# The output product of a memory attention as seven block products in two halves, with the residual and the next FFN's input put together half by half

## The chip, the cores and the metric

The kernel runs on one core of a Trainium2 chip. The time is the device time of one launch in microseconds (us); the number quoted for a kernel is the median of several launches. Within a launch the engines run at the same time and wait for each other through semaphores: TensorE (PE, matrix products), VectorE (DVE), ScalarE (ACT), GpSimd (POOL), and SyncE (SP), which here starts the weight loads.

## The reference, cut to what matters

The reference is two stacked models of two layers each, in float32, on 256 tokens of width 1024. The change lies in each of the two layers of the first model, where the memory attention ends and the second FFN begins:

```python
def memory_cross_attention(h, mem_n, w_q, w_kv, w_o):
    q = (h @ w_q).reshape(b, s, N_CA_HEADS, CA_HEAD_DIM)          # 4 heads of 128
    k, v = jnp.split((mem_n @ w_kv).reshape(...), 2, axis=2)
    p = jax.nn.softmax(einsum('bshd,bmhd->bhsm', q, k) * 128 ** -0.5)
    o = einsum('bhsm,bmhd->bshd', p, v).reshape(b, s, 512)
    return o @ w_o                                                 # 512 x 1024
...
x = x + memory_cross_attention(rms_norm(x, ca_norm[l]), rms_norm(mem, mem_norm[l]), ...)
x = x + 0.5 * swiglu(rms_norm(x, ffn2_norm[l]), ffn2_w_gu[l], ffn2_w_down[l])
```

## The kernel before

Everything is kept transposed: the residual `xT` is 8 chunks of 128 channels by 256 tokens. Weights come from HBM into a ring of four slots of 1 MB (`ring`, `Loader` on SP); a slot is loaded again when the products that read it are done. The order of the work on each engine is the order of the code in that engine's block; the counters `n(...)` only give each wait its value.

Most matrix products are done as seven block products in place of eight (a Strassen-Winograd scheme). The scheme needs four sums of weight blocks, which DVE makes for each ring slot (`make_sums`: four `tensor_tensor` of 128x512 at L2407, in a fixed sequence of slots, counted by `sums_made`), and four sums of the moving operand's blocks (`turn_x`, `turn_h`). PE waits for `sums_made` before it starts a slot's products.

Down projections of the FFNs do this with `down_s` (L1159): the 1024 output channels are done in two halves, the first in banks 0 to 3 and the second in banks 4 to 7. Each half ends with four counts of `acc_done`. After it comes `boundary_s` (L2694) on DVE: `half(p)` puts the residual of half `p` together out of the seven products (a copy, two adds, nine `scalar_tensor_tensor`), `gained_half` multiplies by the gain of the next norm into `xg`, and with `turn=True` four `turn_x` steps follow. Between half 0 and half 1 it makes the weight sums for the other passes.

The output product of the memory attention is not done so. `memory()` on PE transposes the softmax (L1457), weighs the values (L1467, one head a bank) and then runs `down(coT, CA_H, ...)` (L788): 4 chunks of `coT` times 8 column tiles, 256 tokens wide, so 32 plain products in banks 4 to 7. `coT` is copied out of PSUM on DVE by `outputs` (L2963). `boundary("add", ...)` (L2442) then adds each bank of 2 chunks to `xT` in one `scalar_tensor_tensor` of 128x512 (L2410), makes `xg` and the turned sums, and `first_products` (L1055) starts the next FFN's first tile from `xg` in the order in which the chunks come.

The next FFN is `ffn_s(sums_free=True)`: its first two weight sums are made at the end of `memory()` on DVE. On ACT, `ffn_s` copies four of each tile's products out of PSUM into `topw` or `dmask` (L1919) and computes `silu` of the tile before (L1903) ahead of the third copy.

The functions that the change touches:

Of the kernel before, what the change touches and what calls it, by code (L numbers as in the profile page):

```python
# [8 lines left out]
ALU = mybir.AluOpType  # L9
# [3 lines left out]
P = 128  # L13
D = 1024
S = 256
# [156 lines left out]
def build(nc, io, out, plan, found):  # L172
# [3 lines left out]
    with ctx:  # L176
# [40 lines left out]
        class Carve:  # L217
# [3 lines left out]
            def __call__(self, *dims):  # L221
# [36 lines left out]
        cqT, ckT, cv, coT = ca(CA_H, S), ca(CA_H, S), ca(T, CA_W), ca(CA_H, S)  # L258
        value_parts = [ca(3, P) for _ in range(2)]
        ca = Carve(arena)  # L260
        xbc, scm = ca(8, S), ca(6, S)
# [80 lines left out]
               "sums_made", "pair_read", "pair_staged", "product_done", "snapped", "t_ready", "tg_ready", "turn_done", "turn_kept",  # L342
               "halves_turned", "turned_used", "keys_turned", "keys_doubled", "kv_doubled",
               "rstd2_done", "value_kept", "value_added",
# [86 lines left out]


        PASS = ((0,), (1, 2), (3, 4), (5, 6), (7, 8), (9, 10))

# [153 lines left out]
        def _(sp):  # L588
# [18 lines left out]
            for l in range(DEPTH):  # L607
# [34 lines left out]
                for j in range(2):  # L642
                    ld.cols(io["ca_w_kv"], l, [(0, CA_W + 2 * P * j, 2 * P)], ("product_done", 7))
                ld.down(io["ca_w_o"], l, CA_W)
                ld.ffn_s(io["ffn2_w_gu"], io["ffn2_w_down"], l)
# [52 lines left out]
        def _(pe):  # L698
# [459 lines left out]

            def down_s(passes, first_banks, second_banks=None, all_gu=None, short=False):  # L1159


                tg0, pairs_ = n.value("tg_ready"), passes[-1][-1] + 1
                for half in range(2):
                    if half == 0:
                        first_banks()
                    elif second_banks:
                        second_banks()
                    for js in passes:
                        slots.next(4 if short and js == passes[-1] else 2)
                        a11, a12, a21, a22 = blocks_down(slots.r, len(js))  # L1170
                        i = len(sum_slots)
                        s1, s2, s3, s4 = sums_of(i, S, len(js), sums_in[0])
                        pe.wait_ge(sem["sums_made"], 2 * i + 2)
                        if half == 0:
                            pe.wait_ge(sem["tg_ready"], tg0 + js[-1] + 1)
                        stat = dict(P1=a11, P2=a12, P3=s4, P4=a22, P5=s1, P6=s2, P7=s3)

                        def product(name, where_, part, k):
                            j = js[k]
                            moving = dict(P1=guT[:, 2 * j, 0:P], P2=guT[:, 2 * j + 1, 0:P], P3=guT[:, 2 * j + 1, P:S],  # L1180
                                          P4=Tg[:, j, 3, :], P5=Tg[:, j, 0, :], P6=Tg[:, j, 1, :], P7=Tg[:, j, 2, :])[name]
                            for m in range(2):
                                mm = pe.matmul(bank[4 * half + where_][:, S * part + P * m:S * part + P * (m + 1)],  # L1183
                                               stat[name][:, k, P * m:P * (m + 1)], moving,
                                               start=(j == 0 and part == 0 and m == 0), stop=(j == pairs_ - 1),
                                               skip_group_check=True)
                            return mm

                        if js != passes[-1]:
                            for k in range(len(js)):  # L1190
                                for name, where_, part in DOWN_P:
                                    mm = product(name, where_, part, k)
                            mm.then_inc(sem["down_used"], 1)
                            done = ("down_used", n("down_used"))
                        else:
                            if half == 0 and all_gu:
                                all_gu()
                            for name, where_, part in DOWN_P:
                                for k in range(len(js)):
                                    mm = product(name, where_, part, k)  # L1200
                                if part or name == "P2":
                                    mm.then_inc(sem["acc_done"], 1)
                            done = ("acc_done", n("acc_done", 4))
                        sum_slots.append((slots.loaded, done, (slots.r, len(js), sums_in[0])))
                n("tg_ready", pairs_)

# [185 lines left out]
            def memory():  # L1392
# [333 lines left out]
        def _(act):  # L1726
# [173 lines left out]
            def ffn_s(between=None, early=EARLY_S):  # L1900
# [10 lines left out]
                for f in range(early, N_F):  # L1911
# [137 lines left out]
            for l in range(DEPTH):  # L2049
# [63 lines left out]
                turned(cpT, range(CA_H), T * S)  # L2113
                norm()
                ffn_s()
# [282 lines left out]
        def _(v):  # L2398
# [294 lines left out]

            def boundary_s(kind, gained, scale, rope=False, last_products=None, turn=False):  # L2694

# [50 lines left out]

                for i in range(2, len(PASS) + 2):
                    make_sums()
# [4 lines left out]
                half(0)  # L2753
                make_sums()
                gained_half(0)
# [403 lines left out]
            def memory():  # L3159
# [40 lines left out]
                for j in range(2):  # L3200
# [253 lines left out]
            for l in range(DEPTH):  # L3454
# [62 lines left out]
```

## Time and profile before

| | before |
|---|---|
| median of 3 runs | 2165.32 us (2164.54 to 2165.49) |
| the profiled execution, its own time | 2165.22 us |
| its span (first to last instruction) | 2163.3 us |
| PE busy, share of the span | 2153.2 us, 100% |
| DVE busy | 1525.2 us, 71% |
| ACT busy | 597.2 us, 28% |
| mean granted TensorE clock | 0.999 of full speed |

In the timeline rows below the columns are: start in us from the span's start, duration in us, engine, line of the kernel before, operation, output<-inputs by name, shape, and the number of merged records. In brackets stands how long the engine sat idle before the row, and what it waited for. One float32 product of the code appears as two matmul records. The duration of a merged PE row is modelled past its end by some tenths; the distance from one start to the next is the true pace.

### The profile page before, as it was taken

To read this page: it belongs to the slowest core of one execution; us is meant where nothing else is said; L and a number is where in the kernel's file an instruction comes from. 1 tells how busy PE (TensorE), PEld (TensorE's weight loads), DVE (VectorE), ACT (ScalarE), POOL (GpSimd) and SP (SyncE) were. 2 spreads that over 40 slices of the span, in tenths; PEclk is the share of its full clock that TensorE was granted. 3 is DMA by queue.
4 is the path that set the end of the run, shared out by engine and by line. 5 is a ranking of instruction groups with operands and counts; after the bars stand their busy time and mean duration, and the time that the engine had idled before them with its cause. 6 is when DMAs were issued, how large, how long until landed. Compare 5 with 4: busy or idle time off the path is not lost.

```text
span 2163.3 us, 44071 instructions
## 1 busy us (share of the span) xinstructions
PE 2153.2 (100%) x17524; PEld 2071.3 (96%) x17524; DVE 1525.2 (71%) x3182; ACT 597.2 (28%) x1610; POOL 464.0 (21%) x652
## 2 busy tenths in 40 slices
PE   9999999999999999999999999999999999999998
PEld 8999999899999999999998999999989999889998
DVE  6775856787776677668477777765758774768775
ACT  2210233512221022004433222201425520434530
POOL 1210003600222022100153002211214431313440
PEclk9999999999999999999999999999999999999999
DMA  9556654443754566556544445555636646637653
GB/s 255 163 162 180 166 143 127 135 144 117 190 164 156 173 172 171 162 168 164 147 118 126 167 132 163 165 179 142 180 100 174 174 157 168 175 98 180 163 165 109
DMA packets 571605, 340.40 MB, mean 157 GB/s; under 512 B 45332, under 2 KB 567432, under 8 KB 571400
## 3 DMA queue, kind: packets, MB, share of 16 engines
q1 hardware_dynamic: 566736, 335.46, 55.0%
q8 instruction: 139, 2.28, 0.5%
q10 hardware_dynamic: 4392, 1.08, 0.2%
q0 software_dynamic: 272, 1.05, 0.1%
q14 instruction: 66, 0.54, 0.1%
HBM read 336.49 MB, written 1.05 MB: 156 GB/s over the span
## 4 chain that ended last, share of the span: by engine, by line
PE 85%; issue 8%; POOLq 3%; POOL 2%; DVE 2%; ACT 0%; DVEq 0%; ACTq 0%
PE bank L1105 40%; PE bank L1183 16%; PE bank L719 7%; PE bank L788 4%; PE bank L728 3%; PE bank L905 3%; PE bank L1381 2%; PE bank L1348 1%; PE bank L1341 1%; PE bank L1055 1%; POOLq L2312 1%; POOL arena L2314 1%; PE bank L1230 1%; DVE arena L2410 1%; PE bank L1530 1%
## 5 line engine op out<-in xcount | busy, mean ns | idle before, releaser
L1105 PE MATMUL bank<-work,arena 128*128 128x128 f32 x3096 | 388.1, 275 | 0.9 <-ACT topw L1919 0.9
L1105 PEld LDWEIGHTS bank<-work,arena 128*128 128x128 f32 x3096 | 366.5, 192 | 1.3 <-ACT topw L1919 1.3
L2407 DVE TENSOR_TENSOR arena<-ring 128x512 f32<-128x512 f32 (+1 forms) x424 | 282.2, 707 | 91.1 <-PE bank L1183 73.0
L1183 PE MATMUL bank<-gates,arena 128*128 128x128 f32 x1584 | 216.1, 275 | 0.0
L1183 PEld LDWEIGHTS bank<-gates,arena 128*128 128x128 f32 x1584 | 196.2, 192 | 0.0
L1105 PE MATMUL bank<-hT,ring 128*128 128x128 f32 x1392 | 183.9, 275 | 0.0
L1105 PEld LDWEIGHTS bank<-hT,ring 128*128 128x128 f32 x1392 | 169.6, 192 | 0.5 <-DVE work L2407 0.2
L1105 PE MATMUL bank<-work,ring 128*128 128x128 f32 x1264 | 166.3, 275 | 0.0
L2173 POOL TENSOR_TENSOR small<-small 128x2 f32<-128x2 f32 x17 | 13.4, 788 | 707.3 <-DVE small L2404 685.0
L2407 DVE TENSOR_TENSOR arena<-arena,ring 128x512 f32<-128x512 f32 (+1 forms) x212 | 146.7, 692 | 20.0 <-issue 0.4
L2407 DVE TENSOR_TENSOR arena<-ring,arena 128x512 f32<-128x512 f32 (+1 forms) x212 | 145.8, 688 | 15.7
L1105 PEld LDWEIGHTS bank<-work,ring 128*128 128x128 f32 x1264 | 153.5, 192 | 0.0
L1740 ACT ACTIVATE hT<-xT 128x512 f32<-128x512 f32 x48 | 30.0, 628 | 433.2 <-DVE xT L2410 406.8
L1183 PE MATMUL bank<-work,ring 128*128 128x128 f32 x1056 | 139.2, 275 | 0.0
L1105 PE MATMUL bank<-xg,ring 128*128 128x128 f32 x1008 | 133.1, 275 | 0.0
L1183 PEld LDWEIGHTS bank<-work,ring 128*128 128x128 f32 x1056 | 128.3, 192 | 0.5 <-DVE arena L2407 0.5
L1105 PEld LDWEIGHTS bank<-xg,ring 128*128 128x128 f32 x1008 | 122.7, 192 | 0.0
L719 PE MATMUL bank<-hT,ring 128*128 128x256 f32 x544 | 121.0, 381 | 0.0
L719 PEld LDWEIGHTS bank<-hT,ring 128*128 128x128 f32 x544 | 102.3, 190 | 15.7 <-issue 1.7
L2272 POOL TENSOR_TENSOR e<-e,rbc 128x256 f32<-128x256 f32 x66 | 53.4, 809 | 286.2 <-ACT e L1903 286.2
L719 PE MATMUL bank<-xg,ring 128*128 128x256 f32 x480 | 107.5, 380 | 0.0
L1919 ACT ACTIVATE topw<-bank 128x128 f32<-128x128 f32 x172 | 47.6, 277 | 208.2 <-PE bank L1105 208.2
(487 smaller groups left out, 3992.1 us busy)
## 6 DMA issues: line engine op xcount, KB each, us to landing
ring<-in_ffn_w_gu SPq DMA_DIRECT2D x174, 512.0 KB, 5.2
ring<-in_w_in SPq DMA_DIRECT2D x126, 512.0 KB, 5.1
ring<-in_ffn_w_down SPq DMA_DIRECT2D x112, 512.0 KB, 4.5
ring<-in_ffn_w_up SPq DMA_DIRECT2D x84, 512.0 KB, 5.3
ring<-in_w_out SPq DMA_DIRECT2D x16, 1024.0 KB, 5.1
ring<-in_ca_w_kv SPq DMA_DIRECT2D x8, 1024.0 KB, 5.2
ring<-in_ffn_w_down SPq DMA_DIRECT2D x24, 256.0 KB, 2.9
ring<-in_w_in SPq DMA_DIRECT2D x20, 256.0 KB, 4.1
```

Source lines behind the costliest of these rows:

```text
L719: mm = pe.matmul(b[0:width, 0:S], view[:, c, a:a + width], src[:, c, :], start=(k == 0), stop=(k == C - 1))
L728: mm = pe.matmul(b[:, 0:width], src[:, c, t * P:(t + 1) * P], view[:, c, 0:width], start=(c == 0), stop=(c == C - 1))
L788: return pe.matmul(acc(m), view[0:r, k % 2, m * P:(m + 1) * P], self.src[0:r, self.order[k], :], start=(k == 0 and m % 2 == 0), stop=(k == ...
L905: mm = pe.matmul(out_, a[:, c, :], b_[:, c, :], start=(c == 0), stop=(c == 3))
L1055: mm = pe.matmul(out_, a[:, c, :], b_[:, c, :], start=(start and c == cs[0]), stop=(stop and c == cs[-1]), skip_group_check=True)
L1105: mm = pe.matmul(out_, a[:, c, :], b_[:, c, :], start=(start and c == 0), stop=(c == 3), skip_group_check=True)
L1183: mm = pe.matmul(bank[4 * half + where_][:, S * part + P * m:S * part + P * (m + 1)], stat[name][:, k, P * m:P * (m + 1)], moving, start=( ...
L1381: mm = pe.matmul(out_, a[:, c, :], b_[:, c, :], start=(snap == 0 and c == 0), stop=(c == 3), skip_group_check=True)
L1740: ins = act.activation(hT[:, 2 * k:2 * k + 2, :], xT[:, 2 * k:2 * k + 2, :], ACT.Square)
L1919: act.activation(keep[:, k, :], src, ACT.Copy).then_inc(sem["snapped"], 1)
L2272: pool.tensor_tensor(g, g, rbc[:, :], ALU.mult).then_inc(sem["gate_spread"], 1)
L2407: return v.tensor_tensor(out_, a, b, op)
```

## The change

Seen from the engines:

- PE: the 32 plain products of `down` become `down_s` over the two chunk pairs of `coT`, in one pass a half: per half 7 block products of 2 chunk pairs and 2 column tiles, 28 products of 128 tokens, 56 in all. In the first half pair 0 comes first with all seven, then pair 1. The first product waits for the copies of `coT`, the second for `co_turned`. The values are weighed in banks 4 to 7.
- DVE: two `make_sums` for the two slots of `ca_w_o` are added in `memory()`, one before the softmax's division and one before the copies of `coT`; behind each pair of copies four `tensor_tensor` of 128x128 make the block sums `Tc`. `boundary` is replaced by `boundary_s(..., ahead=True)`, which makes no weight sums of its own.
- ACT: two of the gain products move to ACT (`norm(..., gained=...)`), and in every FFN the `silu` of tile 0 comes after the third copy of tile 1 in place of before it.
- SP: each of the two slots is loaded by two DMAs of 512 KB in place of one of 1 MB, and is free again half by half.

```diff
@@ memory() on PE
-                    b = free("attn_done")
+                    b = bank[4 + h]
+                    where["attn_done"].append(4 + h)
...
-                weighed = banks.released() - CA_H
-                down(coT, CA_H, lambda k: (sem["dve_released"], weighed + k + 1))
+                banks.all_free()
+                weighed = n("dve_released", CA_H)
+                turned = n("co_turned", CA_H // 2)
+                down_s(PASS_CO, lambda: None, attended=lambda j, name: (
+                    (sem["dve_released"], weighed - CA_H + 2 * j + 2) if name == "P1"
+                    else (sem["co_turned"], turned - CA_H // 2 + j + 1)))
+                chunk_order[0] = (4, 5, 0, 1, 6, 7, 2, 3)
@@ down_s on PE, last pass of a half
+                            ahead = 1 if attended and half == 0 else 0
+                            for name, where_, part in DOWN_P if ahead else ():
+                                if name in ("P1", "P6"):
+                                    pe.wait_ge(*attended(0, name))
+                                product(name, where_, part, 0)
                             for name, where_, part in DOWN_P:
-                                for k in range(len(js)):
+                                if ahead and name in ("P1", "P6"):
+                                    pe.wait_ge(*attended(1, name))
+                                for k in range(ahead, len(js)):
@@ ffn_s on ACT
-                        if f and k == (3 if early else 2):
+                        if f and k == (3 if early or f == 1 else 2):
                             silu(f - 1)
@@ norm before ffn_s on ACT
-                norm()
+                norm((2, 0, 3, 1), gained=lambda c: gain("ffn2", l, c))
@@ boundary_s on DVE
-                for i in range(2, len(PASS) + 2):
+                for i in range(0 if ahead else 2, 0 if ahead else len(PASS) + 2):
                     make_sums()
...
                 half(0)
-                make_sums()
+                if not ahead:
+                    make_sums()
                 gained_half(0)
...
-                for i in range(len(PASS) + 3, 2 * len(PASS) + (1 if turn else 0)):
+                for i in range(0 if ahead else len(PASS) + 3, 0 if ahead else 2 * len(PASS) + (1 if turn else 0)):
                     make_sums()
                 half(1)
@@ memory() on DVE
                     less_max(csc[:, t, :, :], t, CA_H, S)
                     v.drain()
+                make_sums()
                 for t in range(T):
                     v.wait_ge(sem["exp_out"], n("exp_out"))
                     over_sum(csc[:, t, :, :], t, CA_H, S)
...
-                outputs(lambda i: coT[:, i, :], CA_H)
+                make_sums()
+                for j in range(2):
+                    outputs(lambda i: coT[:, 2 * j + i, :], 2)
+                    v.drain()
+                    b11, b12, b21, b22 = (coT[:, 2 * j + k, P * t:P * (t + 1)] for k in range(2) for t in range(T))
+                    t1, t2, t3, t4 = (Tc[:, j, k, :] for k in range(4))
+                    tt(t1, b12, b11, ALU.subtract)
+                    tt(t3, b22, b12, ALU.subtract)
+                    v.drain()
+                    tt(t2, b22, t1, ALU.subtract)
+                    v.drain()
+                    tt(t4, b21, t2, ALU.subtract).then_inc(sem["co_turned"], 1)
                 n("act_released", CA_H)
                 for _ in range(2):
                     make_sums()
@@ the layer on DVE
-                boundary("add", lambda c: gain("ffn2", l, c), turn=True)
+                boundary_s("add", lambda c: gain("ffn2", l, c), 1.0, turn=True, ahead=True)
```

The order of DVE's instructions at three places of layer 0 (layer 1 is the same). First the softmax of the memory attention, before, and then after the change; `work` holds the scores, `gates` the place of the weight sums, `ring` the weights.

```order
L2403 TENSOR_SCALAR small<-small 128x4
L2953 RECIPROCAL small<-small 128x4
L2407 TENSOR_TENSOR work<-work,small 128x1024
L2407 TENSOR_TENSOR arena<-bank,arena 128x2x128
L2407 TENSOR_TENSOR arena<-arena,bank 128x128
```

```order
L2423 TENSOR_SCALAR small<-small 128x4
L2427 TENSOR_TENSOR gates<-ring 128x512 x2
L2427 TENSOR_TENSOR gates<-gates,ring 128x512
L2427 TENSOR_TENSOR gates<-ring,gates 128x512
L2974 RECIPROCAL small<-small 128x4
L2427 TENSOR_TENSOR work<-work,small 128x1024
```

A weight sum of four instructions now stands between the last maximum and the division, for which PE's transposes wait.

Second, the end of the memory attention on DVE, before and after; `COPY arena<-bank` is `coT`, `work<-arena` after the change its block sums, and the last rows of each are the sums for the FFN.

```order
L2407 TENSOR_TENSOR arena<-bank,arena 128x2x128
L2407 TENSOR_TENSOR arena<-arena 128x128
L2963 COPY arena<-bank 128x256 x4
L2407 TENSOR_TENSOR arena<-ring 128x512 x2
L2407 TENSOR_TENSOR arena<-arena,ring 128x512
L2407 TENSOR_TENSOR arena<-ring,arena 128x512
```

```order
L2427 TENSOR_TENSOR arena<-bank,arena 128x2x128
L2427 TENSOR_TENSOR arena<-arena 128x128
L2427 TENSOR_TENSOR gates<-ring 128x512 x2
L2427 TENSOR_TENSOR gates<-gates,ring 128x512
L2427 TENSOR_TENSOR gates<-ring,gates 128x512
L2984 COPY arena<-bank 128x256 x2
L2427 TENSOR_TENSOR work<-arena 128x128 x2
L2427 TENSOR_TENSOR work<-arena,work 128x128 x2
L2984 COPY arena<-bank 128x256 x2
L2427 TENSOR_TENSOR work<-arena 128x128 x2
L2427 TENSOR_TENSOR work<-arena,work 128x128 x2
L2427 TENSOR_TENSOR arena<-ring 128x512 x2
```

A second weight sum now precedes the copies, and the block sums stand between them.

Third, the boundary on DVE, before and, of the change, its first half; the second half repeats these rows with two of the four `xg` products.

```order
L2410 SCALAR_TENSOR_TENSOR xT<-bank,xT 128x512
L2403 TENSOR_SCALAR xg<-xT,gains 128x256 x2
L2410 SCALAR_TENSOR_TENSOR xT<-bank,xT 128x512
L2403 TENSOR_SCALAR xg<-xT,gains 128x256 x2
L2407 TENSOR_TENSOR work<-xg 128x512
L2410 SCALAR_TENSOR_TENSOR xT<-bank,xT 128x512
L2403 TENSOR_SCALAR xg<-xT,gains 128x256 x2
L2407 TENSOR_TENSOR work<-xg,work 128x256
```

```order
L2739 COPY e<-bank 128x2x128
L2430 SCALAR_TENSOR_TENSOR xT<-bank,xT 128x2x128
L2427 TENSOR_TENSOR e<-e,bank 128x2x128
L2430 SCALAR_TENSOR_TENSOR xT<-e,xT 128x2x128
L2427 TENSOR_TENSOR e<-e,bank 128x2x128
L2430 SCALAR_TENSOR_TENSOR xT<-e,xT 128x2x128 x2
L2430 SCALAR_TENSOR_TENSOR xT<-bank,xT 128x2x128 x5
L2423 TENSOR_SCALAR xg<-xT,gains 128x256 x4
L2427 TENSOR_TENSOR work<-xg 128x256
L2427 TENSOR_TENSOR work<-xg,work 128x256
```

Four adds of 128x512, one a bank, became 24 instructions of 256 elements, 12 a half, and the last `xg` stands behind both halves.

## Rows read from the trace of the kernel before

**Rows 1.** The page's part 1, PE: busy us, share, instructions.
```profile
PE 2153.2 (100%) x17524; PEld 2071.3 (96%) x17524; DVE 1525.2 (71%) x3182; ACT 597.2 (28%) x1610; POOL 464.0 (21%) x652
```
**Rows 2.** Waits of PE: in total us, times, longest.
```profile
PE bank L1105 <- ACT topw L1919: 0.9, 2, 0.5
```
**Rows 3.** Timeline of PE, end of the memory attention to the FFN, layer 0.
```profile
519.29 1.91 PE L1457 MATMUL bank<-consts,work 128*128 128x128 f32 x16
521.04 3.62 PE L1467 MATMUL bank<-work,arena 128*128 128x256 f32 x16
524.49 13.98 PE L788 MATMUL bank<-arena,ring 128*128 128x256 f32 x64
538.31 1.05 PE L1055 MATMUL bank<-xg,ring 128*128 128x128 f32 x8
539.20 0.61 PE L1055 MATMUL bank<-xg,arena 128*128 128x128 f32 x4
...
545.14 1.06 PE L1105 MATMUL bank<-xg,ring 128*128 128x128 f32 x8
...
549.57 1.16 PE L1105 MATMUL bank<-work,arena 128*128 128x128 f32 x8 [0.47 <-ACT topw L1919]
```
**Rows 4.** Timeline of DVE, softmax to the copies of coT, layer 0.
```profile
507.84 1.29 DVE L2407 TENSOR_TENSOR gates<-ring 128x512 f32<-128x512 f32 x2 [0.16 <-PE bank L1105]
...
510.60 1.21 DVE L2947 TENSOR_REDUCE small<-work 128x4 f32<-128x1024 f32 x1
...
513.45 0.17 DVE L2403 TENSOR_SCALAR small<-small 128x4 f32<-128x4 f32 x1
...
516.17 0.18 DVE L2953 RECIPROCAL small<-small 128x4 f32<-128x4 f32 x1 [0.49 <-ACT work L1807]
516.42 1.23 DVE L2407 TENSOR_TENSOR work<-work,small 128x1024 f32<-128x1024 f32 x1
517.89 0.42 DVE L2407 TENSOR_TENSOR arena<-bank,arena 128x256 f32<-128x256 f32 x1 [0.24 <-PE bank L1105]
518.23 0.28 DVE L2407 TENSOR_TENSOR arena<-arena,bank 128x128 f32<-128x128 f32 x1
518.58 0.29 DVE L2407 TENSOR_TENSOR arena<-arena 128x128 f32<-128x128 f32 x1
...
521.16 0.28 DVE L2407 TENSOR_TENSOR arena<-arena 128x128 f32<-128x128 f32 x1
522.10 0.42 DVE L2963 COPY arena<-bank 128x256 f32<-128x256 f32 x1 [0.66 <-PE bank L1467]
```
**Rows 5.** Timeline of DVE, a first half(0) behind the FFN of layer 0.
```profile
709.62 0.42 DVE L2719 COPY e<-bank 128x256 f32<-128x256 f32 x1
...
714.68 1.29 DVE L2407 TENSOR_TENSOR arena<-ring 128x512 f32<-128x512 f32 x2 [0.16 <-issue]
```
**Rows 6.** Timeline of DVE behind half(1) of the same boundary.
```profile
748.29 0.61 DVE L2403 TENSOR_SCALAR xg<-xT,gains 128x256 f32<-128x256 f32 x2
749.00 0.43 DVE L2407 TENSOR_TENSOR work<-xg 128x256 f32<-128x256 f32 x1
...
750.70 1.95 DVE L2407 TENSOR_TENSOR hT<-hT 128x512 f32<-128x512 f32 x3
```
**Rows 7.** Timeline of PE at the same boundary.
```profile
747.30 0.61 PE L1055 MATMUL bank<-xg,ring 128*128 128x128 f32 x4
...
748.96 0.71 PE L1055 MATMUL bank<-xg,ring 128*128 128x128 f32 x4 [0.16 <-DVE xg L2403]
...
754.67 1.06 PE L1105 MATMUL bank<-xg,ring 128*128 128x128 f32 x8
```
**Rows 8.** Windows: us, busy of PE, PEld, DVE, ACT, POOL; PEclk; DMA, GB/s.
```profile
524.49:538.31 13.82, 13.82 (x66) 12.16 (x65) 11.65 (x23) 1.89 (x3) 0.00 (x0) 1.00 0.00 1
...
2156.00:2163.30 7.30, 1.25 (x11) 1.00 (x11) 1.57 (x3) 1.37 (x2) 0.70 (x1) 0.82 0.42 144
```
**Rows 9.** Timeline of ACT, between tiles 0 and 1 of the FFN, layer 0.
```profile
547.64 1.28 ACT L1903 ACT_TABLE_LOAD   x1
```

More of the change, by code:

```diff
@@ L259, in build @@
         value_parts = [ca(3, P) for _ in range(2)]
+        Tc = work[:, 4096:5120].rearrange("p (j i s) -> p j i s", i=4, s=P)
         ca = Carve(arena)
@@ L342, in build @@
                "sums_made", "pair_read", "pair_staged", "product_done", "snapped", "t_ready", "tg_ready", "turn_done", "turn_kept",
-               "halves_turned", "turned_used", "keys_turned", "keys_doubled", "kv_doubled",
+               "halves_turned", "turned_used", "keys_turned", "keys_doubled", "co_turned", "kv_doubled",
                "rstd2_done", "value_kept", "value_added",
@@ L430, in build @@
         MEM_SETS = ((6, 3, 7), (0, 2, 1), (4, 2, 5), (6, 3, 7))
+        PASS_CO = ((0, 1),)
         PASS = ((0,), (1, 2), (3, 4), (5, 6), (7, 8), (9, 10))
@@ L643, in _ @@
                     ld.cols(io["ca_w_kv"], l, [(0, CA_W + 2 * P * j, 2 * P)], ("product_done", 7))
-                ld.down(io["ca_w_o"], l, CA_W)
+                ld.down_s(io["ca_w_o"], l, PASS_CO)
                 ld.ffn_s(io["ffn2_w_gu"], io["ffn2_w_down"], l)
@@ L1157, in ffn2_s, with down_s @@
                 chunk_order[0] = (4, 5, 0, 1, 6, 7, 2, 3)
-            def down_s(passes, first_banks, second_banks=None, all_gu=None, short=False):
+            def down_s(passes, first_banks, second_banks=None, all_gu=None, short=False, attended=None):
+                if attended:
+                    src, turned_src, place = coT, Tc, mem_sums
+                else:
+                    src, turned_src, place = guT, Tg, sums_in[0]
                 tg0, pairs_ = n.value("tg_ready"), passes[-1][-1] + 1
@@ L1171, in down_s @@
                         i = len(sum_slots)
-                        s1, s2, s3, s4 = sums_of(i, S, len(js), sums_in[0])
+                        s1, s2, s3, s4 = sums_of(i, S, len(js), place)
                         pe.wait_ge(sem["sums_made"], 2 * i + 2)
-                        if half == 0:
+                        if half == 0 and not attended:
                             pe.wait_ge(sem["tg_ready"], tg0 + js[-1] + 1)
@@ L1179, in product @@
                             j = js[k]
-                            moving = dict(P1=guT[:, 2 * j, 0:P], P2=guT[:, 2 * j + 1, 0:P], P3=guT[:, 2 * j + 1, P:S],
-                                          P4=Tg[:, j, 3, :], P5=Tg[:, j, 0, :], P6=Tg[:, j, 1, :], P7=Tg[:, j, 2, :])[name]
+                            moving = dict(P1=src[:, 2 * j, 0:P], P2=src[:, 2 * j + 1, 0:P], P3=src[:, 2 * j + 1, P:S],
+                                          P4=turned_src[:, j, 3, :], P5=turned_src[:, j, 0, :],
+                                          P6=turned_src[:, j, 1, :], P7=turned_src[:, j, 2, :])[name]
                             for m in range(2):
@@ L1203, in down_s @@
                             done = ("acc_done", n("acc_done", 4))
-                        sum_slots.append((slots.loaded, done, (slots.r, len(js), sums_in[0])))
-                n("tg_ready", pairs_)
+                        sum_slots.append((slots.loaded, done, (slots.r, len(js), place)))
+                n("tg_ready", 0 if attended else pairs_)
             def two_banks(groups, products):
@@ L2692, in ffn_s, with boundary_s @@
                         between(f)
-            def boundary_s(kind, gained, scale, rope=False, last_products=None, turn=False):
+            def boundary_s(kind, gained, scale, rope=False, last_products=None, turn=False, ahead=False):
                 squares_at = {0: (2,), 2: (), 3: (3,), 1: (1,)}
```

## The prediction

> **What bounds the kernel now.** I read the page's busy shares first: PE is busy for practically the whole span [rows 1], so a PE product that goes is a gain, and any wait added to PE is a loss that nothing gives back. The list of PE's waits is next: it holds almost nothing, and one entry belongs to this place, 0.9 us in two waits for a copy on ACT [rows 2]. Then the timelines of PE and DVE around the end of the memory attention in layer 0, since the change lives there, and the same boundary behind an FFN, where the new code already runs. The reader is to see that PE runs through this place without a gap [rows 3], while DVE is at work for 11.65 of the 13.82 us of the output product [rows 8]. DVE is nearly full there although it does little per bank. Layer 1 has the same rows 735.22 us later, so I work out one layer and double it.
>
> **What the change saves on PE.** 64 records, 32 products of 256 tokens, take 524.49 to 538.31, 13.82 us, 0.432 us each. A product of 128 tokens takes 0.223 us (538.31 to 539.20, 8 records, 4 products) [rows 3]. 56 of them are 12.50 us, so 1.32 us less a layer, 2.6 us in all.
>
> The 0.47 us wait at tile 1 of the FFN [rows 3] comes of a table load of 1.28 us [rows 9] and the `silu` behind it, queued ahead of the third copy on ACT. The third copy now goes ahead of them, and the fourth is needed only after two more groups of four products (1.8 us), longer than load and `silu`. I take 0.47 us a layer as gained, 0.94 in all, bounds 0 and 0.94.
>
> The loads are the same bytes in half-sized DMAs and are due long before; with the slots now freed half by half they start no later than before. I cost them at nothing: no queue waits on them in this stretch.
>
> **What it costs: DVE's chain.** From the end of the last maximum (513.45 + 0.17) DVE now has one unbroken list of work up to the last `xg`, and PE cannot start the upper part of the FFN's first tile without that. I walk it with durations of the rows, in the times of the profiled execution.
>
> 1. Weight sum for the first slot of `ca_w_o`: 507.84 to 510.60 is 2.76 us [rows 4]. From 513.70 to 516.46. The exponentials that DVE waited for before are finished by then, so that idle time is the only part hidden.
> 2. Two divisions: reciprocal and product 1.56 us, then 516.17 to 517.89, 1.72 us, with the hand-over [rows 4]: to 519.74. Before, it was 517.89, so the softmax is 1.85 us late. PE wanted it at 519.29 [rows 3], and stands some 0.4 us.
> 3. Value sums, 517.89 to 521.16 + 0.28 [rows 4], 3.55 us: to 523.29. PE's weighing waits for their first half at 521.6 and ends at 521.6 + 3.46 = 525.1, against 524.49 before.
> 4. Weight sum for the second slot, 2.76 us, from 523.37 to 526.13. It stands ahead of the copies. Before, the first copy ran at 522.10 as soon as PE was done with it [rows 4]; now all four heads are weighed before one is copied.
> 5. Two copies at a pace of 0.34 us, then four instructions of 128x128 of 0.28 us, the last two each behind a drain at a pace of 0.35 us [rows 4], 1.3 us for the four with the hand-over: pair 0 copied at 526.9, turned at 528.2, pair 1 turned at 530.2. PE stands from 525.1 to 527.0, does P1, stands again to 528.3, and then has 26 products for the rest of half 0, which ends at 534.1; half 1 ends at 540.4.
> 6. The FFN's two weight sums, 5.52 us: 530.10 to 535.62. They were hidden behind the output product before; they are now in the chain.
> 7. `half(0)`: a run of it that waits for nothing goes from 709.62 to 714.52 (the next row less its 0.16 us of idle) [rows 5]; with the hand-over 4.96 us. To 540.58, when PE is already through half 1.
> 8. Four `xg` products at 0.27 us, a drain, and the turned sums, 749.00 to 750.70, 1.70 us [rows 6], then one add of squares, 0.77 us: to 544.27.
> 9. `half(1)`, another 4.96 us, nothing of it beside half 1's products: to 549.23. Two `xg` products of 0.61 us in all, 0.09 us behind it [rows 6]: 549.93.
>
> PE's wait for this ends at 549.99. At the boundary behind the FFN the same wait ends at 748.96, and tile 1's products start at 754.67, 5.71 us later [rows 7]; in that row DVE is the later one by little, and the six first products, which need only half 0, are done long before. So tile 1 starts at 555.70 where it started at 545.14 [rows 3]: 10.56 us late in each layer, with the shorter product already in it. PE stands still twice there: from 540.4 to 541.8, since the six first products write banks that `half(0)` still reads and wait for its `xg`, and behind them from 543.1 to 549.99, 6.9 us. Less 0.47 us this is 10.1 us a layer, 20.2 us in all.
>
> **The clock.** Before, the granted clock is 1.00 all through this place, and in the last window, where PE has 1.25 us of products in 7.30 us, its mean is 0.82 [rows 8]: in an idle stretch of some microseconds it does fall from 2.4 to 1.2 GHz. No row shows a product at the lower level. What a gap of 6.9 us costs here is bounded by nothing and by 5.71 us a layer, the whole stretch from the last `xg` to tile 1 at half the pace. I take 1.5 us a layer, a quarter of the way up: a part of those 5.71 us is DVE's turned sums, 1.70 us [rows 6], which do not slow and which PE waits for anyway, and the four products beside them at half pace still nearly fit. That makes 3.0 us in all.
>
> The Trainium skill's page "TensorE: Matmul & The Clock Gate", section "Why this matters for your kernels", has it that gaps in the stream of products send the array back to half rate, and it lists keeping them short as the way to avoid a drop in the middle of a kernel. The trace agrees as far as its last window goes. By that rule the drop is paid in each layer; without it the time would be 3 us lower than my forecast. It speaks against a change that trades products for a gap.
>
> **The sum.** Span 2163.3 + 20.2 + 3.0 = 2186.5 us. The profiled execution took 2165.22 us, 0.10 below the median of the runs, so 2165.3 + 23.2 = 2188.5 us.
>
> **Rivals.**
>
> - *The chain as worked out, but the clock stays up.* For it: the gap in the last window of the program is not much longer than 6.9 us, and its drop came somewhere inside it [rows 8]. Against it: the mean of 0.82 says that the lower level held for more than a third of that window, so the drop comes well before its end. 2165.3 + 20.2 = 2185.5 us. Chance 0.24.
> - *The clock falls and returns late, up to the whole of the first tile.* 2165.3 + 20.2 + 2 x 5.7 = 2197 us at most, say 2192 to 2197. Chance 0.10.
> - *DVE's chain does not hold PE, the count of products decides.* This needs DVE to keep up: the added 5.5 us of weight sums, 2.6 us of block sums and 7 us more of residual work would have to fit in idle time, of which DVE has 2.2 us in the 13.82 us of the output product. The price is a gain: 2165.3 - 2.6 - 0.9 = 2161.8 us. It decides only if the last `xg` comes within 1.3 us of half 1's end, and I have it 9.5 us behind. Chance 0.03.
> - *A part of the chain is off: the weight sums meet less waiting or the halves overlap.* If steps 6 to 9 were 4 us a layer shorter, 2180 us. Nothing in the rows speaks for it. Chance 0.05.
>
> The forecast itself, chain and a short clock drop, has 0.58.
>
> **How the numbers follow.** Forecast 2188.5. Range 2183.5 to 2193.5: it takes in the case without the drop and half of the way to the late return, and leaves out the rival that is faster, the shorter chain and the late return, together under 0.2. A difference of less than 0.2% (4.3 us) cannot be told from no change here. The third rival's 3.5 us lies within it; faster by more needs more than it gives. So faster 0.01, within 0.03, slower 0.96.
>
> **What would show it right or wrong.** In the changed profile PE should show, once a layer, short gaps of about 0.4, 1.9 and 0.9 us before and in the first of the seven-product groups, and of about 1.4 and 6.9 us before the FFN's first tile, released by an `xg` of DVE. DVE should have no idle row between the last maximum and that `xg`. `half(0)` should start near 535.6 and end when PE is already through half 1. The granted clock of the stretch behind the long gap should be below 1.00. The waits for `topw` at tile 1 should be gone. I am wrong if PE's gap before the first tile is under 4 us, if DVE shows idle time in the chain, or if the median is below 2180 us.

## The result, and the profile after

| | before | after the change |
|---|---|---|
| median (4 runs each) | 2165.40 us (2164.54 to 2167.44) | 2195.61 us (2194.22 to 2197.12) |
| ratio, 95% interval | | 1.014 [1.0128, 1.0152] |
| span of the profiled execution | 2163.3 us | 2192.4 us |
| mean granted TensorE clock | 0.999 | 0.993 |

The change makes the kernel 30.2 us slower; the prediction had 23.2 us and its range ended at 2193.5 us. Span against span it is 29.1 us, where 23.2 were forecast. The page's part 1 answers to [rows 1]:

```profile
PE 2161.0 (99%) x17620; PEld 2079.0 (95%) x17620; DVE 1549.7 (71%) x3252; ACT 599.5 (27%) x1614; POOL 465.9 (21%) x652
```

PE is "busy" for 7.8 us longer although it has less to compute. In some places the same product takes twice as long, and there the granted clock is at its lower level (windows below). The waits of PE (in total us, times, longest) answer to [rows 2]:

```profile
PE bank L1057 <- DVE xg L2423: 17.2, 5, 5.9
PE bank L1190 <- DVE arena L2984: 3.5, 2, 1.8
...
PE bank L1190 <- DVE work L2427: 1.1, 2, 0.5
PE bank L1471 <- DVEq L3221: 0.5, 2, 0.2
```

The waits for `topw` are gone, and those that the prediction named are there: for the softmax (L1471), for the copies of `coT` and its block sums (L1190), for `xg` (L1057). Together they are 22.3 us. The fifth wait for `xg`, 0.2 us, stood at the boundary behind the FFN before the change too [rows 7]. PE's timeline of layer 0 after the change, to be read beside [rows 3]:

```profile
519.63 1.97 PE L1471 MATMUL bank<-consts,work 128*128 128x128 f32 x16 [0.24 <-DVEq L3221]
521.50 3.86 PE L1482 MATMUL bank<-work,arena 128*128 128x256 f32 x16
527.12 0.68 PE L1190 MATMUL bank<-arena,ring 128*128 128x128 f32 x4 [1.76 <-DVE arena L2984]
528.35 1.62 PE L1190 MATMUL bank<-work,gates 128*128 128x128 f32 x8 [0.55 <-DVE work L2427]
...
535.44 1.50 PE L1190 MATMUL bank<-arena,ring 128*128 128x128 f32 x12
...
545.13 0.68 PE L1057 MATMUL bank<-xg,ring 128*128 128x128 f32 x4 [2.83 <-DVE xg L2423]
...
553.19 1.22 PE L1057 MATMUL bank<-xg,ring 128*128 128x128 f32 x4 [5.89 <-DVE xg L2423]
554.20 1.06 PE L1057 MATMUL bank<-xg,arena 128*128 128x128 f32 x4
555.06 3.39 PE L1057 MATMUL bank<-work,arena 128*128 128x128 f32 x24
...
560.07 1.06 PE L1107 MATMUL bank<-xg,ring 128*128 128x128 f32 x8
```

Tile 1 starts at 560.07, 14.93 us later than before, where 10.56 were forecast, and 1.5 more for the clock. DVE's timeline of the same stretch shows at which step the rest begins; the rows answer to [rows 4 to 6]:

```profile
513.71 1.30 DVE L2427 TENSOR_TENSOR gates<-ring 128x512 f32<-128x512 f32 x2 [0.16 <-issue]
...
519.73 0.42 DVE L2427 TENSOR_TENSOR arena<-bank,arena 128x256 f32<-128x256 f32 x1 [0.23 <-issue]
...
523.47 1.29 DVE L2427 TENSOR_TENSOR gates<-ring 128x512 f32<-128x512 f32 x2 [0.19 <-issue]
...
526.23 0.75 DVE L2984 COPY arena<-bank 128x256 f32<-128x256 f32 x2
...
530.20 1.29 DVE L2427 TENSOR_TENSOR arena<-ring 128x512 f32<-128x512 f32 x2
...
536.09 1.29 DVE L2427 TENSOR_TENSOR arena<-ring 128x512 f32<-128x512 f32 x2 [3.05 <-PE bank L1190]
...
538.85 0.42 DVE L2739 COPY e<-bank 128x256 f32<-128x256 f32 x1
...
547.52 0.42 DVE L2739 COPY e<-bank 128x256 f32<-128x256 f32 x1
...
552.52 0.61 DVE L2423 TENSOR_SCALAR xg<-xT,gains 128x256 f32<-128x256 f32 x2
```

Up to 530.20 each step is where the walk had it, within 0.1 us (513.70, 519.74, 523.37, 526.13, 530.10). Then DVE stands idle for 3.05 us in the middle of the list that was to have no idle row, ahead of the FFN's second weight sum, and everything behind it is 3.2 us late. In layer 1 the same wait is 1.43 us, and inside `half(0)` DVE is idle for another 0.42 us, for which the profile shows nothing that it waited for:

```profile
1284.51 1.29 DVE L2427 TENSOR_TENSOR arena<-ring 128x512 f32<-128x512 f32 x2 [1.43 <-PE bank L1190]
...
1288.44 0.42 DVE L2427 TENSOR_TENSOR e<-e,bank 128x256 f32<-128x256 f32 x1 [0.42 <-issue]
```

The clock is the second thing. Windows of the changed kernel (us, busy of PE, PEld, DVE, ACT, POOL, then the granted clock): the gaps ahead of half 0's second group in layer 0, half 0 and a part of it, the stretch around the long gap, then layer 1's half 0 and its stretch from the last `xg` on.

```profile
525.40:528.40 3.00, 0.73 (x5) 0.57 (x5) 2.68 (x9) 0.00 (x0) 0.00 (x0) 1.00 0.00 0
527.00:535.44 8.44, 7.77 (x53) 7.61 (x53) 5.41 (x14) 0.00 (x0) 0.00 (x0) 0.80 0.01 2
529.40:532.00 2.60, 2.60 (x14) 2.60 (x14) 2.36 (x6) 0.00 (x0) 0.00 (x0) 0.50 0.00 0
546.00:556.00 10.00, 4.11 (x20) 3.81 (x19) 9.05 (x24) 2.50 (x6) 0.00 (x0) 0.50 0.14 34
...
1277.00:1285.00 8.00, 7.28 (x63) 7.12 (x64) 5.92 (x16) 0.00 (x0) 0.00 (x0) 1.00 0.01 2
1301.90:1308.00 6.10, 6.04 (x32) 6.04 (x33) 3.34 (x8) 0.95 (x4) 0.00 (x0) 0.57 0.00 0
```

After the long gap the clock is at its lower level, 0.50 or 1.2 GHz. Two products take 0.86 us there (554.20 to 555.06), against 0.45 us at the upper level. From the last `xg` to tile 1 it is 6.88 us in layer 0 (553.19 to 560.07) and 7.91 in layer 1 (1301.96 to 1309.87), against 5.71 [rows 7]. The clock fell a second time in layer 0 alone, right behind the two short gaps at the start of the output product: it is still 1.00 in them and 0.50 from 529.40 to 532.00, when PE is at work again. From half 0's second group to the start of its last it is 7.09 us there (528.35 to 535.44, the last row merged with half 1's first group), against 5.46 in layer 1 (1278.40 to 1283.86).

### The profile page after: what moved, and what is told of

Its sections match the earlier page's. It is cut to its first block, busy times and chain, and to the rows that moved or that the text cites. A ratio compares the mean times of both kernels' runs of the same rounds, so it can differ in the third digit from the quotient of the medians.

```text
span 2192.4 us, 44377 instructions
## 1 busy us (share of the span) xinstructions
PE 2161.0 (99%) x17620; PEld 2079.0 (95%) x17620; DVE 1549.7 (71%) x3252; ACT 599.5 (27%) x1614; POOL 465.9 (21%) x652
## 4 chain that ended last, share of the span: by engine, by line
PE 81%; issue 8%; DVE 4%; POOLq 3%; POOL 2%; DVEq 2%; ACT 0%; ACTq 0%
PE bank L1107 39%; PE bank L1190 16%; PE bank L721 7%; PE bank L730 3%; PE bank L907 3%; PE bank L1395 2%; PE bank L790 2%; PE bank L1362 1%; PE bank L1057 1%; PE bank L1355 1%; POOLq L2332 1%; POOL arena L2334 1%; PE bank L1244 1%; DVE arena L2430 1%; PE bank L1550 1%
## 5 line engine op out<-in xcount | busy, mean ns | idle before, releaser
L1190 PE MATMUL bank<-gates,arena 128*128 128x128 f32 x1584 | 216.1, 275 | 0.0
L1190 PEld LDWEIGHTS bank<-gates,arena 128*128 128x128 f32 x1584 | 196.2, 192 | 0.0
L1107 PE MATMUL bank<-work,ring 128*128 128x128 f32 x1264 | 166.3, 275 | 0.0
L1107 PEld LDWEIGHTS bank<-work,ring 128*128 128x128 f32 x1264 | 153.5, 192 | 0.0
L1190 PE MATMUL bank<-work,ring 128*128 128x128 f32 x1088 | 144.2, 276 | 0.0
L1190 PEld LDWEIGHTS bank<-work,ring 128*128 128x128 f32 x1088 | 132.8, 192 | 0.5 <-DVE arena L2427 0.5
```

The source lines that it names most:

```text
L1107: mm = pe.matmul(out_, a[:, c, :], b_[:, c, :], start=(start and c == 0), stop=(c == 3), skip_group_check=True)
```

## The experiments

All but `silu_again` have at least four runs, beside runs of the kernel before on the same chip (medians 2165.0 to 2165.2 us). Ratios are to the kernel before. In the profiled executions the first 8 us of a launch differ by up to 0.9 us, so the spans compare no finer than that; times of rows are compared where less is at stake.

| kernel | median | ratio, 95% interval | span |
|---|---|---|---|
| `no_release_wait` | 2189.58 | 1.0115 [1.0101, 1.0128] | 2187.4 |
| `busy_gaps` | 2188.99 | 1.0112 [1.0098, 1.0125] | 2186.9 |
| `both` | 2186.36 | 1.0099 [1.0084, 1.0115] | 2184.3 |
| `silu_alone` | 2164.39 | 0.9997 [0.9988, 1.0006] | 2163.2 |
| `silu_again` | 2164.04 (one run) | | 2162.3 |
| `before_two_sums` | 2171.31 | 1.003 [1.0018, 1.0042] | 2170.4 |
| `pool_four` | 2192.32 | 1.0125 [1.011, 1.014] | 2191.1 |
| `pool_sums` | 2184.30 | 1.009 [1.0073, 1.0107] | 2182.1 |
| `short_list` | 2172.63 | 1.0036 [1.0022, 1.0051] | 2170.8 |

**`no_release_wait`.** `make_sums` lets a weight sum wait for the end of the slot three places back in the sequence. For the FFN's second sum that is now `ca_w_o`'s first slot, whose end is half 0's `acc_done`, though its sums lie in `gates` and the FFN's in `arena`. The edit takes that one slot out of the rule:

```diff
                         if attended and half == 0:
+                            no_release.append(len(sum_slots))
...
-                if i >= 3:
+                if i >= 3 and i - 3 not in no_release:
```

> The changed kernel (span 2192.4 us), in which the FFN's second weight sum no longer waits for the end of half 0 of the output product. Theory A: the 3.05 us (layer 0) and 1.43 us (layer 1, and 0.42 us right behind it) that DVE waits there are in the chain to the last xg, so both go: span about 2187.5 us. Theory B: the wait only stands in for one that comes next (half 0's own products), and the excess over the forecast is the lower clock alone: span within 1 us of 2192.4.

DVE's and PE's timelines of this kernel:

```profile
533.25 1.29 DVE L2430 TENSOR_TENSOR arena<-ring 128x512 f32<-128x512 f32 x2
...
536.00 0.42 DVE L2742 COPY e<-bank 128x256 f32<-128x256 f32 x1
...
549.67 0.61 DVE L2426 TENSOR_SCALAR xg<-xT,gains 128x256 f32<-128x256 f32 x2
```

```profile
550.34 1.22 PE L1058 MATMUL bank<-xg,ring 128*128 128x128 f32 x4 [6.41 <-DVE xg L2426]
...
557.32 1.06 PE L1108 MATMUL bank<-xg,ring 128*128 128x128 f32 x8
```

The idle row is gone, `half(0)` starts 2.85 us earlier, and the span is 5.0 us shorter. The wait was the larger part of what the forecast missed. With the clock still low it is 6.98 us from the last `xg` to tile 1. The 0.42 us idle in `half(0)` of layer 1, which I had expected to go too, stays: 0.43 us ahead of 1284.49, so it is no part of the needless wait.

**`busy_gaps`.** Products of constants, whose results nothing uses, fill PE's gaps: 8 and 2 before and in the first group of sevens, 12 ahead of half 1's last group, 24 before the last `xg`. The needless wait stays.

```diff
+            def fill_gap(b, a, count):
+                for _ in range(count):
+                    pe.matmul(bank[b][:, a:a + P], ident, ones, start=True, stop=True, skip_group_check=True)
...
+                    if busy_next[0]:
+                        fill_gap(1, 0, 24)
+                    busy_next[0] = False
                     pe.wait_ge(sem["xg_ready"], x0 + 4)
```

> The changed kernel with extra products of constants into banks that are free at the moment, which fill PE's waits: 8 and 2 in the first half's waits, 12 ahead of the last product of half 1, 24 behind the FFN's six first products. They add no wait. Theory A: the granted clock stays at 1.00; the stretch from the last xg to tile 1 falls from 6.88 and 7.91 to 5.7 us, and half 0 of layer 0 ends 1.3 us or more earlier, so that DVE's wait falls from 3.05 to about 1.4 us: span about 2187.4 us. Theory B (all the excess is clock): about 2183.5 us. Theory C (the clock costs nothing, since DVE sets the pace): 2192 us.

PE's timeline:

```profile
550.97 0.71 PE L1057 MATMUL bank<-xg,ring 128*128 128x128 f32 x4 [1.12 <-DVE xg L2439]
...
556.68 1.06 PE L1110 MATMUL bank<-xg,ring 128*128 128x128 f32 x8
```

The stretch is 5.71 us, just as at the boundary before the change, and the needless wait falls to 1.42 us, layer 1's value. The clock costs 5.5 us of span in the changed kernel (4.9 if the launch's start is left out), partly through that wait: with half 0 slow, its end comes later, and DVE waits for its end.

**`both`.** The two edits together (22 products in the last gap in place of 24).

> Both edits together (22 in place of 24 products in the last gap). Theory A: what is left is DVE's chain as it was worked out before the run, 10.6 us a layer less 0.5 us: span 2183.5 us, with the last xg of layer 0 at 549.9 us. If another cost was overlooked, the span stays above 2185 us.

DVE's and PE's timelines:

```profile
535.43 0.42 DVE L2758 COPY e<-bank 128x256 f32<-128x256 f32 x1
...
549.11 0.61 DVE L2442 TENSOR_SCALAR xg<-xT,gains 128x256 f32<-128x256 f32 x2
```

```profile
549.78 0.71 PE L1058 MATMUL bank<-xg,ring 128*128 128x128 f32 x4 [0.45 <-DVE xg L2442]
...
555.76 1.06 PE L1111 MATMUL bank<-xg,ring 128*128 128x128 f32 x8
```

The walk had 535.62 for `half(0)`, 549.93 for the end of the last `xg` (here 549.72) and 555.70 for tile 1 (here 555.76). Without the two faults the worked-out chain holds within 0.3 us. They overlap: 5.0 and 5.5 us apart, 8.1 together, and 1.6 us of the difference is the part of layer 0's wait that the clock made. The span is 0.8 us over my sum. About half of that is the idle row of DVE in `half(0)` of layer 1, which has no counterpart in `half(0)` of layer 0:

```profile
1282.92 0.43 DVE L2449 SCALAR_TENSOR_TENSOR xT<-e,xT 128x256 f32<-128x256 f32 x1 [0.43 <-issue]
```

It stands in layer 1's `half(0)` in the changed kernel, in `no_release_wait`, in `busy_gaps` and here. What causes it is open, and so are the smaller steps that make up the rest (0.13 us at 1092 and 0.2 us in all behind 1300).

**`silu_alone`, `silu_again`.** The kernel before with the reorder on ACT alone.

```diff
-                        if f and k == (3 if early else 2):
+                        if f and k == (3 if early or f == 1 else 2):
```

> The kernel before with one edit: silu of tile 0 behind the third copy of tile 1 on ACT. Theory: the two waits of 0.47 us at tile 1 go, nothing else moves: span 2162.4 us, 0.9 us under the 2163.3 us before, too little for the timed runs to tell. Rival: the fourth copy, now behind table load and silu, makes PE wait in its turn: span within 0.2 us of 2163.3 us.

> The silu edit alone once more. The first profile gained 0.49 us in each layer and lost 0.68 us in one wait of the mixer's output product at 1189.6 us. If that wait is chance, the span is about 2162.4 us here; if the edit causes it, it stands again at the same place and the span is 2163.2 us.

Both waits for `topw` are gone, and from one layer's FFN to the next 0.49 us less passes. But in the mixer of layer 1 there is a new wait that the kernel before does not have; PE's waits in `silu_alone`:

```profile
PE bank L1381 <- DVE b L2407: 0.7, 1, 0.7
```

It stands again in `silu_again` (0.70 us at 1188.67), so it is no accident of one run. That span is 2162.3 us even so, since the launch's first 8 us were 0.94 us shorter than in the kernel before; from there to the end it gains 0.1 us, and `silu_alone` 0.2. The wait does not need the `silu` edit: it is 0.79 us at the same product in `before_two_sums`, which arrives there 2.8 us later than the kernel before and does not have the edit. It seems to hang on when the engines arrive there; why is open. Over 11 runs the edit is 0.6 us faster in the median, and its interval contains no difference at all: of the 0.98 us that the two layers save, about 0.2 are left, since PE is 0.78 us later behind that wait.

**`before_two_sums`.** The kernel before, with two groups of four `tensor_tensor` of 128x512 added on DVE at the places of steps 1 and 4. Their results are used by nobody.

```diff
                     v.drain()
+                extra_sums(0)
...
+                extra_sums(1)
                 outputs(lambda i: coT[:, i, :], CA_H)
```

> The kernel before with nothing but two additional groups of four 128x512 instructions on DVE at the places where the change puts its two weight sums (they read the residual and write a free tile; nobody reads the result). Theory A: the first makes the transposes 0.35 us late, the second makes the copies of coT late so that the output product starts 2.1 us late, and the old boundary hides the rest: span 2163.3 + 4.2 = 2167.5 us. If the sums are what makes the change slow, without the new residual work: above 2175 us.

PE's timeline:

```profile
526.87 14.05 PE L788 MATMUL bank<-arena,ring 128*128 128x256 f32 x64 [1.35 <-DVE arena L2975]
...
547.59 0.61 PE L1105 MATMUL bank<-xg,ring 128*128 128x128 f32 x4
```

Even in the old scheme, which needs no sums, the two cost 2.45 us a layer at tile 1, 4.9 of the 7.1 us of span. Of the other 2.2 us, 1.2 lie at the mixer's output product of layer 1, where `silu_alone` waits too; the rest is smaller and was not followed up. My expectation left them out and was 2.9 us low.

**`pool_four`.** The changed kernel without the needless wait, and all four weight sums of a layer's place (two for `ca_w_o`, two for the FFN) on GpSimd.

```diff
+                for k in range(4):
...
+                    pool.wait_ge(sem[loaded[0]], loaded[1])
...
+                    pool.tensor_tensor(s1, a21, a22, ALU.add)
+                    pool.tensor_tensor(s3, a11, a21, ALU.subtract)
+                    pool.drain()
+                    pool.tensor_tensor(s2, s1, a11, ALU.subtract)
+                    pool.drain()
+                    pool.tensor_tensor(s4, a12, s2, ALU.subtract).then_inc(sem["co_sums"], 1)
...
-                make_sums()
+                made[0] += 1
```

> The changed kernel with four weight sums of each layer (the two of ca_w_o and the first two of the FFN) made by GpSimd in place of VectorE, each as soon as its ring slot is loaded, and without the needless wait. A GpSimd instruction of this shape takes 1.27 us in the trace before, so a sum takes 5.1 us and the four end at about 508, 514, 523 and 530 us in layer 0, all ahead of their products. Theory A (the residual is late because DVE's list ahead of it is too long): half(0) starts at about 528.6 beside PE's products, half(1) ends 0.9 us behind half 1's last product as at the other boundary, and tile 1 of the FFN starts at 544.4, 0.8 us earlier than in the kernel before; the clock stays up: span about 2160.7 us, 2.6 us under the kernel before. Theory B (the new residual work itself, 10 us of DVE a layer, is too much whatever stands ahead of it): tile 1 starts later than 550, span above 2173 us. Theory C: GpSimd slows VectorE beside it, span between 2163 and 2170 us.

A clear miss, by 30 us. DVE's block sums, the GpSimd rows beside them, and PE's second group:

```profile
525.36 2.25 DVE L2454 TENSOR_TENSOR work<-arena 128x128 f32<-128x128 f32 x2
527.69 2.73 DVE L2454 TENSOR_TENSOR work<-arena,work 128x128 f32<-128x128 f32 x2
```

```profile
524.92 1.27 POOL L2341 TENSOR_TENSOR arena<-ring 128x512 f32<-128x512 f32 x1
526.15 1.31 POOL L2342 TENSOR_TENSOR arena<-ring 128x512 f32<-128x512 f32 x1
```

```profile
530.47 2.08 PE L1198 MATMUL bank<-work,gates 128*128 128x128 f32 x8 [4.24 <-DVE work L2454]
```

Two pairs of DVE instructions that take 0.49 and 0.66 us in the changed kernel take 2.25 and 2.73 beside GpSimd's, and PE's second group waits 4.24 us for them. The slowed instructions are those with both inputs in SBUF. The rows with an input from a bank keep their 0.42 us. The Trainium skill, page "SBUF — State Buffer", section "Who interferes with whom", has it that a VectorE instruction with two SBUF inputs and a GpSimd instruction that reads SBUF block each other for a whole instruction. This trace agrees: 1.1 to 1.4 us for one DVE instruction is about one GpSimd instruction of 1.27 us.

The second cause was in my reasoning. I had taken it that an empty list ahead of the boundary would let PE set the pace. But `half(1)` starts 8.67 us behind `half(0)` in layer 0 of the changed kernel and of each version of it so far (538.85 and 547.52 above), and the last `xg` is done 14.3 us behind `half(0)`'s start. Even without anything ahead, DVE is later than PE.

**`pool_sums`.** Only the two sums of `ca_w_o` on GpSimd, which end before the copies of `coT`; the needless wait is gone, as in `pool_four`.

> The same for the two sums of ca_w_o alone; the FFN's two stay on VectorE behind the copies. Theory A: the first wait of PE at the weighing, the 1.8 us before and the 0.5 us in the first product group go, and DVE's list ends 3.4 us a layer earlier than with the needless wait alone taken out (2187.4 us): span about 2180.6 us. Theory C (GpSimd slows VectorE): above 2183 us.

The output product starts at 524.12 without a wait, as before the change. Tile 1 starts at 554.18, 9.04 us late in place of 14.93. The chain is shorter as expected; from the last `xg` on it takes 7.67 us with the clock down, where I had allowed less. The miss is 1.5 us of span.

**`short_list`.** What is left was to be DVE's own work for the residual. Here the list is as short as I could make it. The two sums of `ca_w_o` stay on GpSimd, the needless wait stays out, the FFN's second sum moves behind the boundary, and `half(1)` comes before the turned sums and the squares of both halves:

```diff
-                    row_means()
+                    make_sums(row_means)
...
-                if turn:
+                if turn and not ahead:
...
-                        ins = turn_x(step, slice(2, 4))
+                        ins = turn_x(step, slice(0, 4) if ahead else slice(2, 4))
```

> The changed kernel with its list on VectorE made as short as I know how: the two weight sums of the attention's output weights are made on GpSimd, the needless wait before the next FFN's second weight sum is gone and that sum is made behind the boundary, where nothing waits for it soon; the second half of the residual starts right behind the first half's gain products, and the turned sums and squares come after both. Theory A, what is left is the residual's own work on VectorE (two halves of about 5 us and the gain products, against 3 us before), whatever stands ahead of it: the last gain product starts near 541.1 us in layer 0, tile 1's products near 547.5 us, against 545.14 in the kernel before and 560.07 in the changed one; a span of about 2167 us, 25 us under the changed kernel's and still 4 over that of before. Theory B, the shorter product pays once the list is short: tile 1 starts before 545.1 us and the span is under 2163 us. Theory C, the sums on GpSimd and VectorE's own work hold each other up again: single VectorE instructions far above their usual durations between 513 and 530 us, TensorE waits before the output product, and a span of 2172 us or more.

DVE, then PE, then the window behind the gap (`hT<-hT` are the squares):

```profile
540.50 0.62 DVE L2444 TENSOR_SCALAR xg<-xT,gains 128x256 f32<-128x256 f32 x2
...
543.98 2.72 DVE L2448 TENSOR_TENSOR hT<-hT 128x512 f32<-128x512 f32 x4
```

```profile
541.17 1.22 PE L1059 MATMUL bank<-xg,ring 128*128 128x128 f32 x4 [2.65 <-DVE xg L2444]
...
546.75 0.61 PE L751 MATMUL bank<-consts,hT 128*128 128x1 f32 x4 [0.18 <-DVE hT L2448]
...
548.63 1.06 PE L1109 MATMUL bank<-xg,ring 128*128 128x128 f32 x8
```

```profile
541.00:545.00 4.00, 3.83 (x20) 3.83 (x21) 3.67 (x7) 0.97 (x4) 0.00 (x0) 0.57 0.32 78
```

The last `xg` is done at 541.12, for which I had 541.1. Tile 1 is 1.1 us later than expected. The clock is at 0.57 over the 4 us behind the gap, but that is not the reason in layer 0: ahead of tile 1 PE waits for the last of the four squares, which ends at 546.70, 5.58 us behind the last `xg`. The edit had put all turned sums and squares there, and I had not priced that. In layer 1 the squares end 0.23 us before PE uses them (1286.13, 1286.36), so the low clock can have cost no more than about that. Theory B is out: tile 1 is still 3.5 us later than in the kernel before, though the product itself is 1.3 us shorter. Of theory C, the two divisions take 1.51 and 1.75 us in place of 1.23 beside GpSimd, and further ahead (507.15) two instructions of a weight sum take 2.21 us in place of 1.29; PE does not wait for either. The version gains 23 us on the change as made, and loses 0.36% [0.22, 0.51] to the kernel before.

## Why the prediction was wrong

The direction and the main mechanism were right: DVE's list, not PE's products, decides. One wait in that list was missing. The size was too small by 5.9 us of span, more than my range allowed.

- **What held.** PE's saving: the 20 products from 536.78 to 541.25 run at 0.223 us each, as worked out. The `topw` waits went, though part of their gain was given back elsewhere. Steps 1 to 5 and 7 to 9 of layer 0 agree within 0.2 us each, counted from where the step before ends. The gaps before and in the first group were 1.76 and 0.55 us for my 1.9 and 0.9; the softmax gap was 0.24 for 0.4. The two before the FFN's first tile were 2.83 and 5.89 us for 1.4 and 6.9. `both` confirms the whole chain.
- **Step 6 failed.** I wrote that the FFN's two weight sums run from 530.10 to 535.62 without a stop. The second of them waits for half 0's end on PE, by a rule on the slot sequence that the change did not touch but whose slots it shifted. This cost 3.05 us in layer 0 and 1.43 in layer 1. My own walk had half 0 end at 534.1, 1.2 us behind the moment (532.9) at which that sum was due. Had I asked what each `make_sums` waits for, the walk would have shown the wait. `no_release_wait` removes it and 5.0 us of span. Beside the two waits that span holds 0.8 us of clock in layer 1, where the stretch from the last `xg` to tile 1 takes 7.14 us in place of 7.91, and 0.3 us the other way at the launch's start.
- **The clock.** For the stretch from the last `xg` to tile 1, 1.5 us a layer was taken; it was 1.17 and 2.20, together 3.4 for 3.0, well sized. What I left out is that the clock can also fall behind the short gaps at the start of the product. It did so in layer 0 and not in layer 1, with the same 1.76 and 0.55 us. This made half 0 1.6 us longer, and the needless wait passed that on. It is the difference between 3.05 and 1.43.
- **The sum.** Over the forecast of 23.2: 3.2 us in layer 0's chain, 1.9 in layer 1's (the wait of 1.43 and the open 0.42), 0.4 of clock, and 0.4 that layer 1's list starts late. Most of the last are two small steps of PE against the kernel before, 0.13 us at 1096 and 0.19 us at 1204, the second at the product where `silu_alone` waits; their cause is open. That is 5.9, the whole difference of the spans. The median rose by 1.2 us more than the profiled execution: the four runs of the changed kernel fall in two pairs, at 2194.2 and at 2197.0, and the profile is of the lower pair. What sets the pairs apart is open.
- **The rivals.** The clock staying up (2185.5) was tried as `both`, 2186.36 us. The measured 2195.6 lies in the band of the late return of the clock (2192 to 2197), but by accident: that rival put up to 5.7 us a layer on the clock behind the long gap, where 1.17 and 2.20 were measured, and it had no wait in DVE's list. The count of products decides nothing here: the last `xg` comes 11 us behind half 1's end (553.13 and 542.1). The range was too narrow because each of its ends came from the clock, and none from a wait that I had not listed.

## What to carry to other kernels

Where a change inserts steps into a shared sequence, list for every later member of that sequence what it now waits for: a rule of the form "wait for the one three back" points at something else afterwards, even if its code is untouched. Before trading PE products for work on another engine, write that engine's list from the last event that it shares with PE to the first that PE needs: the list is what the change costs, and here it was 10.56 us a layer by the walk, and 10.62 in layer 0 of `both`, for a product 1.32 us shorter. Moving work behind the last of these events does not take it out of the way: PE may need it there too, as it needed the squares in `short_list`. A gap on PE is dearer than its length, since the products behind it run at the lower clock for a while, and a wait elsewhere can pass that on.

## What was not expected of the hardware

- A DVE `tensor_tensor` of 128x128 with both inputs in SBUF took up to 1.4 us beside GpSimd's `tensor_tensor` of 128x512, in place of 0.25 to 0.33; GpSimd's own went from 1.27 to 2.07 us beside DVE's of 128x1024, which went from 1.23 to 1.74.
- The same pair of short gaps (1.76 and 0.55 us with 0.7 us of products between them) was followed by the lower clock in one layer and not in the other, in one execution. In layer 0 the granted clock was 1.00 in the gaps and 0.50 behind them, when PE was at work without a gap (529.40 to 532.00). In `short_list` the gaps of 2.65 and 2.71 us were followed by 4 us at a mean granted clock of 0.57 in layer 0 and 0.64 in layer 1.
